# Constants loaded behind the first turn, and the compressed blocks of both groups in one product

## The edit

The bulk of the constants is issued by ScalarE after its part of the first turn. A one-element square root stands ahead of the squares. The compressed blocks move to another buffer, cleared first, where each group has its own 15 columns and zeros on the other group's partitions; one product of 128 rows and 30 columns replaces two of 64 rows and 15. The weights come from memory once, as two loads, and a third transfer copies them from the lower to the upper partitions.

```diff
--- before.py
+++ after.py
@@ -384,7 +384,7 @@
             return place_[:, 512 * (u % 2):512 * (u % 2) + 512]
 
         q_turned, k_turned = grid(wX[:, 0:1024], 4, T), wX[:, 1024:2048].rearrange("p (a g t) -> p a g t", a=2, g=NG)
-        blkT = proj[:, 0:2 * CMP_LEN * NCMP].rearrange("p (k l n) -> p k l n", k=2, l=CMP_LEN)
+        blkT = block(0, 2)[:, 0:CMP_LEN * 2 * NG * NCMP].rearrange("p (k l g n) -> p k l g n", k=2, l=CMP_LEN, g=NG)
         turned_weights = proj[:, 0:1024]
         squared, squared_early = state[:, 0:2, :], arena[:, 6:8, :]
         root_diag, root_row = dots, gatew
@@ -881,13 +881,11 @@
             def compressed_hidden():
 
                 pe.wait_ge(blk_ready, 1)
-                pe.wait_ge(w1_in, 64)
+                pe.wait_ge(w1_in, 48)
                 for kind in range(2):
                     for l in range(CMP_LEN):
-                        for g in range(NG):
-                            last = mm(ps[0:DH, 2 + g, SIDE[g] + kind * NCMP:][:, 0:NCMP],
-                                      w1[DH * g:DH * g + DH, kind, l, :], blkT[DH * g:DH * g + DH, kind, l, :],
-                                      start=(l == 0), stop=(l == CMP_LEN - 1))
+                        last = mm(ps[0:DH, 2, kind * NG * NCMP:][:, 0:NG * NCMP], w1[:, kind, l, :],
+                                  blkT[:, kind, l].rearrange("p g n -> p (g n)"), start=(l == 0), stop=(l == CMP_LEN - 1))
                 last.then_inc(hid_done, 1)
 
             def compressed_rows():
@@ -1640,13 +1638,14 @@
             act.dma_start(cst[:, lo:hi], consts[:, lo:hi]).then_inc(ident_in, 16)
             act.dma_start(first_rows[G_MIX:G_MIX + KD, :], a["mix_norm"][0].rearrange("(r c) -> r c", c=P)).then_inc(first_in, 16)
             act.dma_start(first_rows[G_LB:G_LB + 2 * HH, :], a["hg_lb_logits"].rearrange("l (r c) -> (l r) c", c=P)).then_inc(first_in, 16)
-            act.dma_start(cst[:, hi:C_WIDTH], consts[:, hi:C_WIDTH]).then_inc(consts_in, 16)
-
-
+
+            act.wait_ge(dve_chain, 1)
+            do(std[0:1, ROOTS.index("mix1"), 31:32], aTm[0:1, 0, 0:1], ACT.Sqrt)
             squares("mix1")
             root("mix1", TT)
             scaled("mix1")
             turn("mix1")
+            act.dma_start(cst[:, hi:C_WIDTH], consts[:, hi:C_WIDTH]).then_inc(consts_in, 16)
             act.wait_ge(lb_in, 1)
             do(lbw[:, 1:3, :], lbw[:, 1:3, :], ACT.Exp).then_inc(lb_exp, 1)
             i0 = CHUNK_AT["w_in"]
@@ -1671,9 +1670,7 @@
                 do(gates[:, tt, :], src[:, T:T + 24], ACT.Sigmoid)
                 do(tokens(NKW, T, tt), src[:, 0:T], ACT.Copy).then_inc(bank_read[tt], 1)
             act.wait_ge(hid_done, 1)
-            for g in range(NG):
-                last = do(hid[:, g:4:NG, :], grid(ps[0:DH, 2 + g, SIDE[g]:SIDE[g] + 2 * NCMP], 2, NCMP), ACT.Gelu_apprx_tanh)
-            last.then_inc(hid_ready, 1)
+            do(hid[:].rearrange("p a n -> p (a n)"), ps[0:DH, 2, 0:2 * NG * NCMP], ACT.Gelu_apprx_tanh).then_inc(hid_ready, 1)
             root("kc", NG, NCMP)
             for tt in range(TT):
                 token_copy(4, tt, NQ, 512)
@@ -2264,7 +2261,8 @@
                 v.tensor_scalar(var[:, k, 0:n], std[:, k, 0:n], 1.0 / w, EPS, ALU.mult, ALU.add).then_inc(var_ready, 1)
 
 
-            v.memset(aTm[:], 0.0)
+            link(v.memset(aTm[:], 0.0))
+            v.memset(block(0, 2)[:, 0:CMP_LEN * 2 * NG * NCMP], 0.0)
             link(v.memset(reset[:], 1.0))
             v.memset(grid(reset[:], HH * NCH, CH)[:, :, 0], 0.0)
             dve.wait_ge(cols_turned, 1)
@@ -2299,8 +2297,10 @@
                 xv = hn[:, 0, kind * T:(kind + 1) * T].rearrange("p (n l) -> p l n", l=CMP_STRIDE)
                 for half_ in range(2):
                     ls = slice(half_ * CMP_STRIDE, (half_ + 1) * CMP_STRIDE)
-                    ins = v.tensor_tensor(blkT[:, kind, ls, :], xv[:, :, half_:half_ + NCMP],
-                                          over(pe_col[:, kind, ls], (P, CMP_STRIDE, NCMP)), ALU.add)
+                    for g in range(NG):
+                        rows_ = slice(DH * g, DH * g + DH)
+                        ins = v.tensor_tensor(blkT[rows_, kind, ls, g, :], xv[rows_, :, half_:half_ + NCMP],
+                                              over(pe_col[rows_, kind, ls], (DH, CMP_STRIDE, NCMP)), ALU.add)
             ins.then_inc(blk_ready, 1)
 
             dve.wait_ge(kvc_done, 1)
@@ -3023,11 +3023,12 @@
             for half_ in range(2):
                 to_rows(pe_rows[0:CMP_LEN, :, DH * half_:DH * half_ + DH], a["cmp_pe"][0].rearrange("k l d -> l k d"))
             assert n_rows == N_ROW_DMAS
-            for half_ in range(2):
-                for kind in range(2):
-                    pool.dma_start(w1[DH * half_:DH * half_ + DH, kind], a["cmp_w1"][0, kind].rearrange("(l d) m -> d l m", d=DH)).then_inc(w1_in, 16)
+            for kind in range(2):
+                pool.dma_start(w1[0:DH, kind], a["cmp_w1"][0, kind].rearrange("(l d) m -> d l m", d=DH)).then_inc(w1_in, 16)
             pool.dma_start(w2[:], a["cmp_w2"][0].rearrange("k d m -> d k m")).then_inc(small_in, 16)
             pool.dma_start(walpha[:], a["gla_w_alpha_2"][0]).then_inc(small_in, 16)
+            pool.wait_ge(w1_in, 32)
+            pool.dma_start(w1[DH:2 * DH], w1[0:DH]).then_inc(w1_in, 16)
             pool.wait_ge(hid_done, 1)
             pool.dma_start(keys_raw, a["peer_keys"][0].rearrange("h c k d -> k (h c) d")).then_inc(keys_in, 16)
             pool.wait_ge(cl_o_done, 2)
```

## The program it belongs to

```python
def first_block(x, ...):
    a = rmsnorm(x, mix_norm)                # 256 x 1024
    proj = a @ w_in                         # 1024 x 3352: seven chunks of columns
    (..., n_q, n_kc, n_vc, ...) = jnp.split(proj, SPLIT_POINTS, axis=-1)
    ...

def compress(a, pe, w1, w2):                # a: 2 groups x 256 tokens x 64
    c = a.reshape(B, G, T // 16, 16, 64)
    blk = concatenate([c[:, :, j:j + 15] for j in range(2)], axis=3)
    blk = (blk + pe).reshape(B, G, 15, 32 * 64)   # 15 blocks of 32 tokens
    return gelu(blk @ w1) @ w2                    # w1: 2048 x 64

kc = rmsnorm(compress(heads(k_cmp, G), cmp_pe[0], cmp_w1[0], cmp_w2[0]), k_gain[0])
vc = compress(heads(v_cmp, G), cmp_pe[1], cmp_w1[1], cmp_w2[1])
```

## Baseline

| what | value |
| --- | --- |
| median of three executions | 1645.51 us |
| the profiled execution, and its span | 1653.95 us, 1652.1 us |
| TensorE busy | 85% of the span |
| VectorE, ScalarE, GpSimd busy | 62%, 32%, 31% |
| first 20 us: share of DMA, rate | 0.95, 331 GB/s |
| the constants behind the identity (ScalarE's queue) | 1327.0 KB, issued at 2.11 us |
| loads of the compressing weights (GpSimd's queue) | 4 of 512.0 KB, issued from 14.72 us on, for 4.35 us |
| granted TensorE clock, 33.5 to 37.6 us | 1.00 |
| the same, 37.6 to 43 us, 43 to 49 us, 49 to 54.2 us | 0.77, 0.50, 0.50 |
| the same, 54.2 to 57 us, 57 to 67 us | 1.00, 1.00 |
| share of DMA, 43 to 46 us, 46 to 49 us | 0.93, 0.08 |

### Its profile

How to read it: one execution, slowest core, us unless ns; L and a number is a source line. 1 busy time by engine, 2 the same in 40 slices (tenths; PEclk the granted TensorE clock), 3 DMA queues, 4 the chain that set the end, 5 groups by cost and what they waited for, 6 DMA issues and landing times.

```text
span 1652.1 us, 17529 instructions
## 1 busy us (share of the span) xinstructions
PE 1404.5 (85%) x6630; PEld 950.8 (58%) x6630; DVE 1020.6 (62%) x1845; ACT 534.9 (32%) x819; POOL 518.3 (31%) x553
## 2 busy tenths in 40 slices
PE   7999986877776776777766778999999999999998
PEld 6665656522222222222222236888999888699997
DVE  2245469365656547656654657677788566678863
ACT  3253320311112111111112214684444346454442
POOL 4000025366666666666666760000000000000000
PEclk9899998899999999999999999999999999999999
DMA  9323069699999999999999994433656545356542
GB/s 306 119 102 114 2 223 350 257 408 387 368 371 353 362 399 350 372 372 382 373 373 357 351 372 168 163 143 102 192 167 204 180 167 190 102 159 198 184 173 102
DMA packets 162691, 413.75 MB, mean 250 GB/s; under 512 B 11193, under 2 KB 57515, under 8 KB 162480
## 3 DMA queue, kind: packets, MB, share of 16 engines
q0 software_dynamic: 75632, 272.63, 43.4%
q1 hardware_dynamic: 86656, 138.58, 24.8%
q10 hardware_dynamic: 320, 1.43, 0.2%
HBM read 411.55 MB, written 1.05 MB: 250 GB/s over the span
## 4 chain that ended last, share of the span: by engine, by line
PE 51%; POOL 18%; issue 9%; DMA 9%; DVE 6%; another core or an unknown queue 5%; ACT 2%; SPq 0%; DVEq 0%; ACTq 0%; POOLq 0%
PE ps L1358 15%; POOL arena L3047 8%; PE ps L753 8%; PE ps L1370 7%; DMA arena<-in_peer_u,routes 4%; PE ps L1100 3%; POOL wX L3060 3%; POOL mixed L3060 2%; PE ps L1204 2%; POOL proj L3060 2%; DVE arena L2596 2%; PE ps L1116 2%; PE ps L1083 2%; POOL reset L3060 1%
## 5 line engine op out<-in xcount | busy, mean ns | idle before, releaser
L2596 DVE SCALAR_TENSOR_TENSOR arena<-arena,ps 128x1024 f32<-128x1024 f32 x256 | 306.2, 1219 | 217.2 <-DMA arena<-in_peer_u,routes 187.9
L3047 POOL DMA_INDIRECT arena<-in_peer_u,routes x256 | 249.8, 976 | 141.0 <-issue 71.3
L1862 ACT ACTIVATE state<-cst,gatew 128x128 f32<-128x128 f32 x236 | 84.6, 395 | 408.6 <-PE ps L1204 203.1
L2177 DVE TENSOR_TENSOR w_lo<-ring,w_hi 128x2048 fp32r<-128x2048 f32 x66 | 151.1, 2292 | 84.9 <-ACT w_hi L1991 84.9
L1991 ACT ACTIVATE w_hi<-ring 128x2048 fp32r<-128x2048 f32 x66 | 125.9, 1910 | 136.3 <-issue 71.8
L1204 PE MATMUL ps<-mixed,state 128*128 128x512 f32 x240 | 123.1, 639 | 49.6 <-DMA mixed<-in_peer_v,routes 31.5
L1204 PE MATMUL ps<-proj,state 128*128 128x512 f32 x240 | 120.6, 627 | 51.5 <-DMA proj<-in_peer_v,routes 29.4
L1204 PE MATMUL ps<-wX,state 128*128 128x512 f32 x224 | 112.1, 624 | 43.6 <-DMA wX<-in_peer_v,routes 21.2
L1204 PEld LDWEIGHTS ps<-mixed,state 128*128 128x128 f32 x240 | 43.5, 200 | 128.3 <-issue 115.0
L1204 PEld LDWEIGHTS ps<-proj,state 128*128 128x128 f32 x240 | 41.8, 193 | 127.6 <-issue 106.1
L1204 PEld LDWEIGHTS ps<-wX,state 128*128 128x128 f32 x224 | 39.1, 194 | 116.4 <-issue 111.4
(11 more groups left out here) (497 smaller groups left out, 2421.3 us busy)
## 6 DMA issues: line engine op xcount, KB each, us to landing
ring<-in_ffn_w_up SPq DMA_DIRECT2D x22, 2048.0 KB, 8.8
ring<-in_ffn_w_down SPq DMA_DIRECT2D x10, 2048.0 KB, 8.6
ring<-in_even_w_in SPq DMA_DIRECT2D x7, 2048.0 KB, 8.4
ring<-in_w_in SPq DMA_DIRECT2D x6, 2048.0 KB, 21.4
ring<-in_odd_w_in SPq DMA_DIRECT2D x6, 2048.0 KB, 8.6
ring<-in_peer_wq SPq DMA_DIRECT2D x4, 2048.0 KB, 16.3
ring<-in_w_out SPq DMA_DIRECT2D x2, 2048.0 KB, 7.8
arena<-in_peer_u,routes POOLq DMA_INDIRECT x256
```

Source lines behind the costliest of these rows:

```text
L1862: do(diags[n % DIAGS], ident, ACT.Copy, scale=gatew[:, u * UROWS + b:u * UROWS + b + 1]).then_inc(diag_ready, 1)
L2177: v.tensor_tensor(w_lo[j % 2][:], w, w_hi[j % 2][:].bitcast(F32), ALU.subtract).then_inc(lo_ready, 1)
L2596: v.scalar_tensor_tensor(row, row, 1.0, token_tile(u // PAIR_UNITS), ALU.mult, ALU.mult, accum_out=dots[:, b:b + 1]).then_inc(u_used, 1)
L3047: pool.indirect_dma_start(arena[:, b % GATHER_SLOTS, :], None, a["peer_u"][0], route_of(u, b))\
```

## Timing with the edit

Slower: a run takes 0.62% more time than it did.

The changed kernel took 1656.75 us, median of 19 executions (1653.17 to 1663.42), against 1648.38 us for the kernel before, also 19 (1638.49 to 1655.67). The ratio is 1.0062, with a 95% interval of 1.0044 to 1.0080: slower, by 0.6%. The profiled execution took 1655.43 us.

What follows compares the result with a forecast made beforehand. The prediction took the nearly slack-free chain of waits in the first 60 us to set the time, with savings moving later stages forward. Gains of 3.8 and 5.9 us, 9.7 in all, turned 1645.5 into 1636 us, range 1628 to 1646.

Steps and rivals of the forecast that it cites:

- The sum: First 60 us: earlier start 3.8 us plus shorter hidden layer 5.9 us, 9.7 us saved in all.
- Constants behind the transfer: 3.8 us earlier.: Kernel start: first weights land near 11.3 instead of 15.3 us, turned input ready near 11.1 us; saves 3.8 us.
- The hidden layer takes 5.5 us, a gain of 5.9.: TensorE's compressed hidden layer: 128 full-height instructions instead of 256, 5.5 us instead of 11.35, saving 5.9 us.
- The clock may fall later or recover no sooner, and I count nothing.: The 12 instructions after the hidden layer, 7.95 us, the first 7 at half clock: no gain counted.
- The strongest way to a slower kernel is the copy.: Before the hidden layer: copy taking 21.4 us idles TensorE 17 us, kernel near 1653 us; slower by over 1%, 0.05.

## Looking back

### Why the prediction was wrong

The main cause of the slower time is the new place of the constants, which makes the compressing weights and their copy land too late. Put back to the start, with everything else of the change kept, the constants bring the kernel from 1655.65 to 1648.44 us on one chip, and its ratio to the kernel before from 1.0048 to 1.0012 (0.9988 to 1.0036), which can't be told from no change. The way the time was lost, from the profiles of these two kernels:

- **The constants were moved on to the weights' time.** The DMA engines were near their full share even much later (0.90 to 1.06 over 37 to 44 us, before and after), so 1,327 KB taken from beside the first ring transfer had to be moved beside something else. The loads of the compressing weights landed at 29.3 us instead of 27.3 us, and their copy took 11.8 us (10.7 in a second profile) instead of 9.2; the constants had landed by 22.9 us, before the copy was issued, so what slowed the copy is not shown. The Trainium skill, "DMA: Bandwidth & Descriptors", section on queues, rings and completion order, says that each DMA engine takes turns between the queues that have work for it, packet by packet; the two landings of the loads agree, the weights on GpSimd's queue being slowed by the constants on ScalarE's.
- **TensorE ran dry.** It was ready for the hidden layer at 36.2 us and the copy ended at 41.1: a wait of 5.1 us, 5.2 us in a second profile. With the constants early the copy landed near 36.5 us (27.3 plus 9.2), about 1 us before it was needed. The margin was that small, and the change used it up from both sides.
- **The clock fell in the wait and took back the merged product's gain.** The same 128 instructions took 13.83 us at a granted clock of 0.50 and 7.65 us at 1.00, and the 12 instructions behind them 6.96 and 5.42 us. Side by side on one chip, the changed kernel lost against that with early constants 2.7 us by a later start of the hidden layer, 6.2 us in it and 1.5 us behind it: 10.4 us, of which 8.9 are left at the first gather and 7.2 in the whole time.

**The step that failed.** The sum added 3.8 us of earlier start and 5.9 us of a shorter hidden layer, 9.7 us in all, and counted nothing for a wait for the copy and nothing for what the moved constants would delay; and it took the merged product to run mostly at full clock. Measured by the profiles, the hidden layer ended 6.1 us later than before (55.07 against 48.98 us) instead of 9.7 us earlier. Of these 15.8 us, 5.1 are the wait, 6.2 the half clock that came of it, 2.1 the product's price at full clock (7.65 us instead of 5.5), and 2.4 the start (1.4 us earlier instead of 3.8). So the wait that was left out, with the clock that fell in it, is 11.3 of the 15.8 us.

Point by point:

- *"Constants behind the transfer: 3.8 us earlier."* The right sign and the wrong size. The first product began 2.5 us earlier, took 8.19 us instead of 7.17 and ended 1.5 us earlier; in a second profile it took 7.07 us, and why it differs is open. I had taken the first piece of the turned input, at 11.1 us by the forecast, for the whole: TensorE was itself still turning the input from 9.42 us until it began the first product at 12.86 us. And I counted the bytes as gone from the path without asking whose bytes they would then meet.
- *"The hidden layer takes 5.5 us, a gain of 5.9."* Priced too low even with no wait. I took it at 34 ns an instruction at full clock, from a row of products that write in turns to two halves of the partitions; it is 60 ns at clock 1.00 (7.65 us over 128) and 108 ns at 0.50. With constants moved and weights copied, the two narrow products took 13.77 us, 54 ns each, and so 108 ns a pair: at the same clock merging gains nothing. The Trainium skill, "TensorEngine Tiling (Array Packing)", Key Properties, says that separate tiles of the array can load weights and multiply in parallel; these two numbers agree, for the narrow products stood on separate halves of the rows. At clock 1.00 it is the same: between 38 and 40 us there were 76 narrow instructions in the kernel before, and 38 full-height ones with the constants back.
- *"The clock may fall later or recover no sooner, and I count nothing."* The clock was the whole of the gain on offer: with no wait, the narrow products ran at 0.94 over 37 to 41 us and at 0.50 behind that, the full-height ones at 1.00 to their end, 11.42 us against 7.65.
- *"The strongest way to a slower kernel is the copy."* The mechanism was right and under-rated: I gave a slower kernel a small chance, and expected a wait of a few microseconds to be harmless. The wait was 5.1 us; the clock made it cost twice that.

It takes the constants' new place and the copy together to make the kernel slower, as far as four kernels on one chip show, on which the whole change was not timed. With the constants and the root table moved alone, TensorE waited 1.7 us for the loads and the time was that of the kernel before (1.0005, 0.9994 to 1.0016). With constants moved, merged product and four loads instead of the copy, the wait was 1.5 us, the product still 12.86 us, and the kernel as fast as before (0.9991, 0.9974 to 1.0008). With constants moved, the copy and the narrow products, the wait was 5.0 us and the kernel slower (1.0029, 1.0018 to 1.0040). With the copy, the merged product and the constants early there was no wait and the kernel took 0.9983 of the time before (0.9973 to 0.9993).

What stays open: with only the constants put back the first gather came at 218.6 us, 6.4 us before that of the kernel before, and yet the time can't be told from it on that chip, whose executions of the kernel before lie between 1638.7 and 1655.2 us. The profile of before comes from one of 1653.95 us, so what its shorter executions do differently wasn't seen; likewise the first measurement's 8.4 us between medians is more than the 4.25 us by which the trace is late at the first gather. So the cause is shown for the time between the changed kernel and that with early constants; about half of the 8.4 us isn't located in any trace.

### What to carry to other kernels

While the DMA engines are full, moving a transfer off one path puts it on another: before moving it, list what lands next and how much earlier than needed it lands; here the margin was 1 us. A wait of TensorE ahead of small products is to be priced with the products behind it at half clock, as here (13.83 us behind the wait, 7.65 without it), and a gain in instruction count is to be priced at equal clock. Where narrow products already run side by side, as they did here, merging them is worth something only if it keeps the clock up.

### What was not expected of the hardware

A product of 128 rows, 64 columns and 30 elements costs as much as two of 64 rows and 15 elements at the same clock: 13.83 us for 128 instructions against 13.77 us for 256, both at 0.50, and 38 against 76 instructions in the same two microseconds at 1.00. And the two forms differ in what the clock did: with no idle time ahead of them, the narrow ones ran at 0.94 over 37 to 41 us and at 0.50 after that (one profile), while the full-height ones ran at 1.00 throughout and ended in 7.65 us (two profiles).
